# An encoder trunk's first loads in order of use on one queue, and layer two's memory operand built during layer one's last down projection

**Profiler page.** How to read it: one execution, slowest core, us unless ns; L and a number is a source line. 1 busy time by engine, 2 the same in 40 slices (tenths; PEclk the granted TensorE clock), 3 DMA queues, 4 the chain that set the end, 5 groups by cost and what they waited for, 6 DMA issues and landing times.

```text
span 2773.4 us, 31607 instructions
## 1 busy us (share of the span) xinstructions
PE 2750.3 (99%) x12300; PEld 2278.3 (82%) x12300; DVE 1732.4 (62%) x2123; ACT 1245.7 (45%) x1397; POOL 51.4 (2%) x74
## 2 busy tenths in 40 slices
PE   7999999999999999999999999999999999999999
PEld 5888888888888888888888888888888888888887
DVE  6676555565676576657676755555656665765665
ACT  5445444444444344434364454444444443444443
POOL 0001000000000000000000010000000000000000
PEclk9999999999999999999999999999999999999999
DMA  7544455555555555555565544555555555555554
GB/s 292 197 173 165 163 208 200 193 211 182 198 196 197 190 190 197 197 189 192 196 214 191 186 155 175 199 204 197 212 186 183 199 195 197 194 186 197 184 206 142
DMA packets 76469, 535.83 MB, mean 193 GB/s; under 512 B 8720, under 2 KB 8720, under 8 KB 13104
## 3 DMA queue, kind: packets, MB, share of 16 engines
q1 hardware_dynamic: 71776, 515.99, 52.1%
q0 software_dynamic: 4560, 17.96, 2.0%
HBM read 531.81 MB, written 2.10 MB: 193 GB/s over the span
## 4 chain that ended last, share of the span: by engine, by line
PE 98%; DMA 1%; ACT 0%; DVE 0%; issue 0%; POOL 0%; DVEq 0%; SPq 0%; ACTq 0%; POOLq 0%
PE acc L336 32%; PE acc L338 32%; PE acc L337 32%; PE tr L361 1%; DMA raw<-weights 1%; PE tr L425 1%; PE acc L393 1%; PE tr L408 0%; DMA y<-memT_in 0%; ACT rows L647 0%; PE acc L462 0%; ACT b_hi L659 0%; ACT w_hi L574 0%; DVE w_lo L824 0%; DVE x L943 0%
## 5 line engine op out<-in xcount | busy, mean ns | idle before, releaser
L824 DVE TENSOR_TENSOR w_lo<-raw,w_hi 128x1024 fp32r<-128x1024 f32 x976 | 1192.7, 1226 | 986.2 <-ACT w_hi L574 979.3
L574 ACT ACTIVATE w_hi<-raw 128x1024 fp32r<-128x1024 f32 x976 | 1031.8, 1060 | 1416.8 <-PE acc L338 1406.4
L336 PE MATMUL acc<-w_hi,a_hi 128*128 128x512 f32 x2560 | 1003.4, 392 | 0.0
L338 PE MATMUL acc<-w_hi,a_lo 128*128 128x512 f32 x2560 | 996.4, 389 | 0.0
L337 PE MATMUL acc<-w_lo,a_hi 128*128 128x512 f32 x2560 | 996.1, 389 | 0.0
L338 PEld LDWEIGHTS acc<-w_hi,a_lo 128*128 128x128 f32 x2560 | 480.6, 188 | 100.4
L337 PEld LDWEIGHTS acc<-w_lo,a_hi 128*128 128x128 f32 x2560 | 480.7, 188 | 99.0
L336 PEld LDWEIGHTS acc<-w_hi,a_hi 128*128 128x128 f32 x2560 | 480.7, 188 | 99.0
L336 PE MATMUL acc<-w_hi,b_hi 128*128 128x512 f32 x1344 | 526.0, 391 | 13.1 <-DVE b_lo L982 13.0
L338 PE MATMUL acc<-w_hi,b_lo 128*128 128x512 f32 x1344 | 523.8, 390 | 0.0
L337 PE MATMUL acc<-w_lo,b_hi 128*128 128x512 f32 x1344 | 523.7, 390 | 0.0
(11 more groups left out here) (93 smaller groups left out, 642.8 us busy)
## 6 DMA issues: line engine op xcount, KB each, us to landing
raw<-weights SPq DMA_DIRECT2D x488, 1024.0 KB, 4.8
y<-memT_in POOLq DMA_DIRECT2D x12, 512.0 KB, 7.3
bias<-bias_in POOLq DMA_DIRECT2D x24, 256.0 KB, 4.5
rows<-mem_in POOLq DMA_DIRECT2D x2, 2048.0 KB, 12.3
x<-x_in SPq DMA_DIRECT2D x1, 2048.0 KB, 18.7
out<-x SPq DMA_DIRECT2D x4, 512.0 KB, 5.0
qT<-sguT_in POOLq DMA_DIRECT2D x2, 256.0 KB, 13.0
qT<-gains_in POOLq DMA_DIRECT2D x2, 192.0 KB, 14.8
```

What stands on the lines that cost most here:

```text
L336: pe.matmul(o, hi[:, kt + k, tok], wh, start=first and k == 0, stop=False)
L338: mm = pe.matmul(o, lo[:, kt + k, tok], wh, start=False, stop=last and k == HALF_KT - 1)
L574: act.activation(w_hi[:, h % SPLIT_SLOTS, :], raw[:, slot, part * HALF:(part + 1) * HALF], ACT.Copy).then_inc(hi_ready, 1)
L824: dve.tensor_tensor(w_lo[:, h % SPLIT_SLOTS, :], raw[:, slot, part * HALF:(part + 1) * HALF], w_hi[:, h % SPLIT_SLOTS, :].bitcast(F32), AL ...
```

**Starting point.**

| what | us |
|---|---|
| device time, median of 3 (lowest, highest) | 2775.45 (2775.25, 2777.15) |
| profiled execution, its own time | 2775.22 |
| span of the profile | 2773.4 |
| TensorE (PE) busy in the span | 2750.3 (99%) |
| VectorE (DVE) busy | 1732.4 (62%) |
| ScalarE (ACT) busy | 1245.7 (45%) |
| chain that ended last: share on PE | 98% |

**Computes.**

```python
def hybrid_layer(x, mem, ...):
    h = rms_norm(x, norm_mix)
    z = h @ w_in
    ...
    mkv = rms_norm(mem, mem_norm) @ w_mem_kv      # the first product in the kernel's order
    mk, mv = jnp.split(mkv, 2, axis=-1)
    ...
    y = (g[:, :, 0] * (y_sgu @ w_br_sgu) + g[:, :, 1] * (y_attn @ w_br_attn)
         + g[:, :, 2] * (y_mem @ w_br_mem))
    x = x + y @ w_out
    a, b = jnp.split(rms_norm(x, norm_ffn) @ w_gate_up, 2, axis=-1)
    return x + (jax.nn.silu(a) * b) @ w_down      # "down"
```

**Change tried.** SyncE issues the first loads in the order in which they are used: the first quarter of a weight unit, 256 KB of the transposed memory, the second quarter, and so on; the memory's rows and a transposed load of `x` (into the buffer of `x`) follow on the same queue, and `x` itself once h's operand is built. The loop of the weight loads is written out. Layer one's h operand is made from the transposed load, without TensorE. Layer two's memory operand is loaded and split during layer one's last down part, into the buffers that held h, so the two operand pairs change roles in layer two; the row sums of the memory are no longer taken a second time. The gains are read from the table of both layers, loaded on ScalarE's queue. There are five zero matmuls in place of four, into another accumulator, and no half waits for them.

```diff
+X_UNIT = 3 * KT // UNIT_KT
+TR_Y0 = 6 + NC
+WARM_UP = 5
+MEM_UNIT = N_UNITS - 3 * NC * PART
+        xT = x[:, :, :].rearrange("p t d -> p (t d)").rearrange("p (k s) -> p k s", k=KT)
+        roles = [((a_hi, a_lo), (b_hi, b_lo)), ((b_hi, b_lo), (a_hi, a_lo))]
...
         def _(sp):
-            sp.dma_start(vecs_all[:, :, :], vecs_in).then_inc(vecs_loaded, 16)
-            for s in range(RAW_SLOTS):
-                if s > 0:
-                    sp.wait_ge(mem_loaded[s - 1], 16)
-                if s == RAW_SLOTS - 1:
-                    sp.dma_start(x[:, :, :], x_in.rearrange("b (t p) d -> p (b t) d", p=P)).then_inc(x_loaded, 16)
-                sp.dma_start(raw[:, s, :], stream[s]).then_inc(raw_loaded[s], 16)
-            with sp.Fori(1, DEPTH * N_UNITS // RAW_SLOTS) as i:
...
+            def load_memory(s):
+                kt = slice(s * HALF_KT, (s + 1) * HALF_KT)
+                sp.dma_start(memT[:, kt, :], memT_in[:, kt, :]).then_inc(mem_loaded[s], 16)
+            def load_unit(u):
+                s = u % RAW_SLOTS
+                sp.wait_ge(lo_ready, 2 * (u - RAW_SLOTS) + 2)
+                sp.dma_start(raw[:, s, :], stream[u]).then_inc(raw_loaded[s], 16)
+            sp.dma_start(raw[:, 0, 0:COLS], stream[0, :, 0:COLS]).then_inc(raw_loaded[0], 16)
+            load_memory(0)
+            sp.dma_start(raw[:, 0, COLS:HALF], stream[0, :, COLS:HALF]).then_inc(quarter_loaded, 16)
+            for s in range(RAW_SLOTS):
+                if s > 0:
+                    sp.dma_start(raw[:, s, 0:HALF], stream[s, :, 0:HALF]).then_inc(raw_loaded[s], 16)
+                    load_memory(2 * s)
+                sp.dma_start(raw[:, s, HALF:], stream[s, :, HALF:]).then_inc(second_loaded[s], 16)
+                load_memory(2 * s + 1)
+            sp.dma_start(mem_rows, mem_in.rearrange("b (t p) d -> p (b t) d", p=P)).then_inc(memrow_loaded, 16)
+            load_unit(RAW_SLOTS)
+            sp.dma_start(xT, xT_in).then_inc(xT_loaded, 16)
+            for u in range(RAW_SLOTS + 1, DEPTH * N_UNITS):
+                if u == X_UNIT:
+                    sp.wait_ge(h_ready, NC)
+                    sp.dma_start(x[:, :, :], x_in.rearrange("b (t p) d -> p (b t) d", p=P)).then_inc(x_loaded, 16)
+                if u == MEM_UNIT:
+                    sp.wait_ge(tr_done, TR_Y0)
+                    for s in range(FULL):
+                        load_memory(s)
+                load_unit(u)
...
         def _(pool):
-            load_memory()
             pool.memset(prob_b[:, :, :], 0.0).then_inc(ident_ready, 1)
...
         def _(pe):
-            for t in range(TB):
-                zeros = prob_b[:, :, :].rearrange("p t n -> p (t n)")
-                mm = pe.matmul(acc[1][:, t, :], zeros[:, 0:P], zeros, start=True, stop=True)
-            mm.then_inc(half_used, SPLIT_SLOTS)
+            for i in range(WARM_UP):
+                pe.matmul(acc[2][:, i % TB, :], zeros[:, 0:P], zeros, start=True, stop=True)
...
-                    if h == 6:
-                        wait_taken(1 if layer == 0 else LAST_ACC)
+                    if layer > 0 and h == 6:
+                        wait_taken(LAST_ACC)
                         transposes(x_at(0))
                 for h in range(FULL):
                     chunk(1, *B, first=h, upto=h + 1)
-                    if h in (0, 2, 4):
+                    if layer > 0 and h in (0, 2, 4):
                         transposes(x_at(1 + h // 2))
+                if layer == 0:
+                    for h in range(0, FULL, 2):
+                        pe.wait_ge(h_ready, h // 2 + 1)
+                        chunk(0, *A, first=h, upto=h + 2)
+                        if h == 4:
+                            wait_rows()
+                            transposes(rows_at(R_MK))
...
         def _(act):
+            act.dma_start(vecs_all[:, :, :], vecs_in).then_inc(vecs_loaded, 16)
+            def op_mem(of, s):
+                act.wait_ge(mem_loaded[s], 16 * (of + 1))
+                for kt in range(s * HALF_KT, (s + 1) * HALF_KT):
+                    last = act.activation(roles[of][1][0][:, kt, :], memT[:, kt, :], ACT.Copy,
+                                          scale=vecs_all[:, of, V_MEM + kt:V_MEM + kt + 1])
+                last.then_inc(op_hi, 1)
...
-                        split(2 * groups * NC - FULL)
+                        for k in range(2 * groups * NC - FULL):
+                            split(1)
+                            if layer + 1 < DEPTH and k % 2 == 0:
+                                op_mem(layer + 1, k // 2)
...
         def _(dve):
+                    op_mem(0, 0)
+                    for s in range(1, FULL):
+                        split(1)
+                        op_mem(0, s)
...
-                        add_x(p, 0, 6, 2)
-                        add_x(p, 1, 0, 2 * groups)
-                        add_x(p, 2, 0, 2)
+                        for k in range(2 * groups * NC - FULL):
+                            split(1)
+                            if layer + 1 < DEPTH and k % 2 == 1:
+                                op_mem(layer + 1, k // 2)
+                            if k in (5, 7, 13):
+                                add_x(p, (5, 7, 13).index(k), 0, 0)
```

More of the change, by code:

```diff
@@ L128, in at, with trunk @@
         return self.n.get(name, 0) * times + more
-def trunk(nc, weights, x_in, mem_in, memT_in, vecs_in, gains_in, sguT_in, rope_in, bias_in, out):
+def trunk(nc, weights, x_in, xT_in, mem_in, memT_in, vecs_in, gains_in, sguT_in, rope_in, bias_in, out):
     with ExitStack() as ctx:
@@ L202, in trunk @@
         sgu_done, sums_done, rs_ready = sem("sgu_done"), sem("sums_done"), sem("rs_ready")
-        mem_loaded = [sem(f"mem_loaded{s}") for s in range(RAW_SLOTS)]
+        mem_loaded = [sem(f"mem_loaded{s}") for s in range(FULL)]
+        second_loaded = [sem(f"second_loaded{s}") for s in range(RAW_SLOTS)]
+        quarter_loaded, first_hi, first_ready = sem("quarter_loaded"), sem("first_hi"), sem("first_ready")
+        xT_loaded, h_ready = sem("xT_loaded"), sem("h_ready")
         x_loaded, memrow_loaded = sem("x_loaded"), sem("memrow_loaded")
@@ L287, in scale_head @@
                 n.add("head")
+            pool.wait_ge(half_used, FULL)
+            pool.sem_inc(load_step, 1)
             pool.dma_start(rope[:, :, :, :], rope_in).then_inc(rope_loaded, 16)
             for layer in range(DEPTH):
-                pool.wait_ge(half_used, n.at("half", SPLIT_SLOTS))
-                pool.sem_inc(load_step, 1)
-                pool.dma_start(mem_rows, mem_in.rearrange("b (t p) d -> p (b t) d", p=P)).then_inc(memrow_loaded, 16)
                 pool.wait_ge(scored, n.at("head", 1))
@@ L308, in _ @@
                     load_bias(k, layer)
[L310 to L317, removed]
         @block.tensor
@@ L322, in _ @@
             n = Counts()
-            A, B = (a_hi, a_lo), (b_hi, b_lo)
             def half(acc_i, hi, lo, kt, first, last):
-                pe.wait_ge(lo_ready, n.at("half", 2 * RAW_SLOTS + 1))
-                slot = n.n.get("half", 0) % SPLIT_SLOTS
+                at = n.at("half")
+                slot = at % SPLIT_SLOTS
                 for k in range(HALF_KT):
+                    if at == 0 and k == 0:
+                        pe.wait_ge(first_ready, 1)
+                    elif k == 0 or at == 0:
+                        pe.wait_ge(lo_ready, at + 1)
                     wh = w_hi[:, slot, k * COLS:(k + 1) * COLS]
@@ L430, in _ @@
             pe.wait_ge(ident_ready, 3)
-            for t in range(TB):
-                zeros = prob_b[:, :, :].rearrange("p t n -> p (t n)")
-                mm = pe.matmul(acc[1][:, t, :], zeros[:, 0:P], zeros, start=True, stop=True)
-            mm.then_inc(half_used, SPLIT_SLOTS)
-            n.add("acc1")
+            zeros = prob_b[:, :, :].rearrange("p t n -> p (t n)")
+            for i in range(WARM_UP):
+                pe.matmul(acc[2][:, i % TB, :], zeros[:, 0:P], zeros, start=True, stop=True)
             for layer in range(DEPTH):
+                A, B = roles[layer]
                 for h in range(FULL):
@@ L448, in _ @@
                     chunk(1, *B, first=h, upto=h + 1)
-                    if h in (0, 2, 4):
+                    if layer > 0 and h in (0, 2, 4):
                         transposes(x_at(1 + h // 2))
[L452 to L455, removed]
+                if layer == 0:
[5 more added lines that the diff above has]
+                            transposes(rows_at(R_MK))
+                else:
+                    chunk(0, *A, upto=1, need={0: 3})
+                    wait_rows()
+                    transposes(rows_at(R_MK))
+                    chunk(0, *A, first=1, need={2: 3, 4: 2, 6: 1})
                 chunk(1, *A)
@@ L569, in split @@
                     if part == 0:
-                        act.wait_ge(raw_loaded[slot], n.at("half", 16 - 4 * slot, 2))
-                    act.wait_ge(half_used, n.at("half", 1))
```

(225 more changed lines are left out.)

26 lines of the change are left out of this document (10 added, 16 removed).

**Predicted.** The prediction took TensorE to bound the kernel, busy for 2750.3 of 2773.4 us. Its terms summed to minus 20.8 us, with about 0.8 given back for a ragged start: 2755.5 us, 80% range 2752 to 2762.

**Outcome.** About level: a run takes 0.41% less time than it did.

The changed kernel took 2765.21 us (median of six, 2763.53 to 2766.1) against 2775.49: a ratio of 0.9959, 95% interval 0.9949 to 0.9970. It is faster by 10.3 us, half of the forecast. The profiled execution took 2765.28 us, with a span of 2763.5.

A forecast was written before the change was run, and what follows sets the result against it.

The forecast's parts named there:

- First matmul at 7.2 us, minus 12.3: Kernel start: operands ready at 6 to 7 us, first real matmul near 7.2 in place of 19.54, minus 12.3 us.
- Clock, minus 1.9: First nine real matmuls: 2.1 us in place of 4.01 if zero matmuls run right up to them, minus 1.9 us.
- Transposes of x, minus 4.6: Layer one: transposes of x leave TensorE, about 3.8 us of pipelined work and a 0.8 us wait, minus 4.6.
- Layer two, minus 1.96: Layer two's start: 1.96 us of idle PE go, as the operand is built under the last down.
- "A ragged start", plus 0.8: Start: about 0.8 us given back, as each half needs 768 KB (1.8 us at 422 GB/s) against 2.7 of matmuls.
- The strongest way to slower: Weights' queue: x, its transpose, memory rows and operands, 2 MB each, could cause five 5 us stops: 2780 us; slower 0.03.

**Why the prediction was wrong.**

**The main cause.** TensorE starts its products 10.5 us earlier, but the weights, which ScalarE and VectorE split half by half (512 KB, twelve matmuls), do not come earlier by as much: VectorE takes up half 18, counted from 0, 7.4 us earlier (64.65 us in place of 72.03). TensorE waits 6.1 us for four halves up to that one. With nine more zero matmuls, which delay TensorE's first product by 6.9 us to 15.97 us, and nothing else changed, the kernel took 2763.6 us against 2765.2. Layer one's start is held first by the loads and then by VectorE: with 6.6 us of VectorE's work left out (the norm of the memory keys) the kernel took 2760.4 us. With two weight units loaded ahead of the memory rows, and ScalarE's row sums of the memory behind two more splits, it took 2762.8 us with that norm and 2757.8 without. Whether VectorE's work is too much there, or only stands in the wrong order, no run tells. What is gained, 9.95 us to the last matmul, is the time by which that stage ends earlier (8.15 us, measured at the first transposes of attention's keys and values, 166.46 to 158.31) and the closed gap at layer two (1.8, from there on).

**First matmul at 7.2 us, minus 12.3: mis-sized.** It came at 9.04, minus 10.5. The four records of the zero matmuls before were taken for four instructions, there and in the text on the change; they were two, each f32 matmul leaving two records, so five instructions took 7.62 us, not 4.4. The first operands were ready at 7.30, a little behind the forecast of 6 to 7. The miss cost nothing: with three zero matmuls, and two weight units loaded ahead of the memory rows, the first product started at 7.49 and the time was 2763.3 us, against 2762.2 for the same loads with five.

**Clock, minus 1.9: nearly right at the start, and lost later.** The first nine products took 2.46 us in place of 4.01. (The profile's granted clock is 1.00 there in both kernels; the level before is read from starts 0.43 us apart in place of 0.23.) Behind the wait of 2.18 us before half 18 the granted clock was at the lower level again, 1.7 us dearer for nine matmuls; the forecast had no such wait.

**Transposes of x, minus 4.6: the work and its wait left TensorE.** Layer one has no such row any more. But the time stood in the stage that VectorE and the loads now end, so it cannot be added to the start's 10.5.

**Layer two, minus 1.96: right.** The forecast was that its idle time goes when its memory operand is built under the last down projection. PE is busy for 20.00 of 20 us there, and 1.8 us show between the two markers.

**"A ragged start", plus 0.8: the step that failed.** The forecast gave back 0.8 us for weights that come late at the start; it was 8.5 us (6.1 of waits, 1.7 of clock, the rest in part restarts). It held the bytes of a half against the queue's rate, and left two things out. First, 4 MB of memory rows and transposed x stand in front of the sixth weight unit. At 413 GB/s, the rate from 30 to 40 us with the DMA engines full, they take 10 us, and half 10 waited until 36.34 us for its weights. The Trainium skill, "DMA: Bandwidth & Descriptors", section Bandwidth, gives 425 GB/s for a 16 MB load issued from GpSimd; the trace comes close on SyncE's queue, with 410 to 424 GB/s in the 10 us windows from 10 to 40 us. Second, VectorE's room was judged for layer two only. In the stretch from 39.3 to 65.8 us it has no idle row and needs 26.5 us for eight halves that TensorE uses up in 21.8. Before, a start at 19.54 had hidden this: TensorE took up half 18 some 3.5 us after it was ready.

**The strongest way to slower** was that the loads in the weights' queue stop the weights. It named the right objects, and two of them, the memory rows and the transposed x, did hold the weights back, but not the second limit. The later load of x and layer two's memory loads stopped no weights: the only waits for split weights are the four in the first 70 us, and of these the load of x (issued at 59.55) is ahead of none.

**What to carry to other kernels.**

An earlier start of the engine that bounds the kernel is worth only what the next engine in the chain can follow with: count, half by half, when each product's operands can be ready by the loads in front of it and by the splitting engine's own list, and not from shares of the span. A start that hides latency also hides the limit behind it; delaying the start, by one constant, the number of zero matmuls, shows at once how much of it is worth anything (here 6.9 of 10.5 us were worth nothing). Loads that are wanted later should stand behind the weights that are wanted sooner, and work that waits for a large load should not stand in front of a split in an engine's order; both together gave 2.4 to 2.6 us here.

**What the runs showed of the hardware.**

A wait of about 2 us was followed by the lower clock, but not each time. In the changed kernel, after 2.18 us of idle TensorE before 66.01, eight matmul records of 0.63 to 0.51 us follow. With two weight units ahead of the memory rows a wait of 2.16 us at the same half is followed by such records too. With the row sums later as well, half 18 starts at 64.44, 2.2 us after TensorE fell idle, and the records behind it are 0.39 to 0.47 us from the first. The rise at the start, read from the spacing of the records, moved too: the ten zero records, the same instructions, took 7.62, 6.69, 5.99, 7.32 and 7.00 us in five kernels, and the first product came at 9.04, 8.11, 7.40, 8.74 and 8.42. The Trainium skill, "TensorE: Matmul & The Clock Gate", section Part 1, says that the count of slow matmuls at the start varies from run to run of one kernel; the traces of these five kernels, one execution of each, fit that. Of the six executions of the changed kernel the two with a mean granted clock of 1.0 took 2763.53 and 2764.55 us, the four with 0.999 took 2765.14 to 2766.10. So 1 to 2 us in a difference between two executions here can be the clock alone.
